# Index heads in pairs on the two halves of TensorE's rows, and bf16 counts in the selection

**Profile.** One profiled execution on the slowest core, in us unless ns is written; L12 is line 12 of the kernel. 1 busy time (PEld: TensorE's weight loads), 2 busy tenths in 40 slices (PEclk: granted clock), 3 DMA queues, 4 the chain that ended last, 5 costly groups with the idle time before them and its releaser, 6 DMA issues.

```text
span 2925.1 us, 55502 instructions
## 1 busy us (share of the span) xinstructions
PE 2817.8 (96%) x22476; PEld 2613.4 (89%) x22476; DVE 1514.7 (52%) x3284; ACT 1050.1 (36%) x1881; POOL 361.3 (12%) x427
## 2 busy tenths in 40 slices
PE   6999999999999999999999999999999999999998
PEld 4999999999777799999999999989987768999997
DVE  1322247887978463222463222588777856532234
ACT  4222224545353242222242222355553523422222
POOL 3000002133043110000010000030421520100000
PEclk8999998999999999999989999999999999899998
DMA  6664434222224325445344444341222233232321
GB/s 232 200 206 126 131 111 118 88 59 66 62 67 137 116 84 170 129 130 172 92 120 135 136 124 138 90 139 52 59 59 76 81 120 113 81 96 81 98 77 65
DMA packets 450452, 324.30 MB, mean 111 GB/s; under 512 B 25113, under 2 KB 403345, under 8 KB 449498
## 3 DMA queue, kind: packets, MB, share of 16 engines
q1 hardware_dynamic: 444858, 296.60, 33.8%
q0 software_dynamic: 5408, 25.17, 2.6%
HBM read 310.48 MB, written 11.24 MB: 110 GB/s over the span
## 4 chain that ended last, share of the span: by engine, by line
PE 78%; DVE 14%; ACT 2%; issue 2%; DMA 2%; POOL 0%; SPq 0%; DVEq 0%; ACTq 0%; POOLq 0%
PE PS L1354 78%; DVE lo_over L2025 1%; DVE score L2559 1%; DVE best L2558 1%; DVE W L2489 1%; DVE score L2549 1%; DVE xT L2116 1%; PE PS L1588 1%; DMA stage<-in_w_in 1%; DVE counting L2296 1%; DVE tmpn L2114 1%; DMA mod_open<-in_mod_w 0%; ACT rv L1226 0%; DVE E L2242 0%; DVE cand L2242 0%
## 5 line engine op out<-in xcount | busy, mean ns | idle before, releaser
L1354 PE MATMUL PS<-h_hi,w_hi 128*128 128x260 f32 (+1 forms) x4000 | 833.7, 290 | 8.7 <-DVE lo_over L2025 5.0
L1354 PE MATMUL PS<-h_lo,w_hi 128*128 128x260 f32 (+1 forms) x4000 | 808.2, 284 | 0.0
L1354 PEld LDWEIGHTS PS<-h_hi,w_hi 128*128 128x128 f32 (+1 forms) x4000 | 618.0, 189 | 53.6 <-issue 42.3
L1354 PEld LDWEIGHTS PS<-h_lo,w_hi 128*128 128x128 f32 (+1 forms) x4000 | 619.1, 189 | 0.0
L1354 PE MATMUL PS<-h_hi,lo_apart 128*128 128x260 f32 x2816 | 567.5, 283 | 0.0
L2025 DVE TENSOR_TENSOR lo_apart<-stage,w_hi 128x1024 fp32r<-128x1024 f32 (+2 forms) x304 | 317.8, 1085 | 275.3 <-ACT w_hi L916 272.1
L1354 PEld LDWEIGHTS PS<-h_hi,lo_apart 128*128 128x128 f32 x2816 | 434.6, 189 | 0.0
L916 ACT ACTIVATE w_hi<-stage 128x1024 fp32r<-128x1024 f32 (+4 forms) x442 | 393.5, 923 | 33.4 <-DMA stage<-in_w_in 15.5
L2168 DVE TENSOR_TENSOR hidf<-sil,PS 128x520 f32<-128x520 f32 x88 | 61.3, 697 | 617.3 <-PE PS L1354 617.3
L1354 PE MATMUL PS<-hid_lo,w_hi 128*128 128x260 f32 x1408 | 283.7, 283 | 0.0
L1354 PE MATMUL PS<-hid_hi,w_hi 128*128 128x260 f32 x1408 | 283.0, 282 | 0.0
(11 more groups left out here) (436 smaller groups left out, 3875.1 us busy)
## 6 DMA issues: line engine op xcount, KB each, us to landing
stage<-in_ffn_in SPq DMA_DIRECT2D x176, 512.0 KB, 4.8
mod_stage<-in_mod_w SPq DMA_DIRECT2D x128, 512.0 KB, 6.4
stage<-in_w_in SPq DMA_DIRECT2D x72, 512.0 KB, 3.9
stage<-in_ffn_out SPq DMA_DIRECT2D x64, 384.0 KB, 3.8
stage<-in_ffn_out SPq DMA_DIRECT2D x64, 320.0 KB, 3.4
mod_open<-in_mod_w SPq DMA_DIRECT2D x16, 512.0 KB, 9.6
stage<-in_w_out SPq DMA_DIRECT2D x16, 512.0 KB, 3.8
x_hold<-xT SPq DMA_DIRECT2D x2, 2080.0 KB, 6.5
```

What stands on the lines that cost most here:

```text
L1354: return nc.tensor.matmul(out, lhsT, rhs, start=start, stop=stop)
```

**Old kernel.**

| | before |
|---|---|
| device time, median of 3 runs | 2925.78 us (2916.49 to 2927.43) |
| span of the profiled execution | 2925.1 us |
| TensorE (PE) busy | 2817.8 us, 96% |
| VectorE (DVE) busy | 1514.7 us, 52% |
| ScalarE (ACT) busy | 1050.1 us, 36% |
| share of the chain that ended last | PE 78%, DVE 14%, ACT 2% |

**Reference program.**

```python
def index_scores(q_idx, w_idx, k_idx):
    s = jnp.einsum('bqhd,bsd->bqhs', q_idx, k_idx)                 # 8 heads, width 64
    return jnp.einsum('bqhs,bqh->bqs', jax.nn.relu(s), w_idx * IDX_SCALE)

u, q, k, v, q_idx, k_idx, w_idx, gate_a, gate_b = jnp.split(h @ w_in, splits, axis=-1)
# prompt: scores masked causally, top-k with k = 128 of 512 keys for each token
# sample: top-k with k = 256 of 2049 keys for each of 8 samples
vals, idx = lax.top_k(scores, topk)
```

**Patch.** Heads are read two at a time: head 2m uses rows 0 to 63 with the key tile `kiT`, head 2m + 1 rows 64 to 127 with `kiD`, and both are issued one behind the other in one hook. A pair starts when the relus of all earlier heads are done; before, a head waited for the relu of the head two before it. The heads are distributed anew over the tiles, and ScalarE's order around the taps of the last gate tile changes with it. The counts are written in bf16 and added with a bf16 copy of `samesample`.

```diff
+    same16 = sb("same16", [P, P], BF16)
...
-    cnt = mix("cnt", [P, 1])
+    cnt = mix("cnt", [P, 2], BF16)
...
-    index_beside = {14: (0, 1), 15: (2, 3, 4), 16: (5, 6, 7), 17: (8, 9, 10), 18: (11, 12), 19: (13, 14, 15),
-                    20: (16, 17), 21: (18, 19), 22: (20, 21), 23: (22, 23)}
+    index_beside = {14: (0,), 15: (1, 2), 16: (3,), 17: (4, 5), 18: (6,), 19: (7,), 20: (8,), 21: (9,), 22: (10,), 23: (11,)}
+
+    def index_heads(g):
+
+        return [n for m in index_beside[g] for n in (2 * m, 2 * m + 1)]
...
             own = Chain(dve, dve_own)
             dve.wait_ge(consts_ready, 1)
+            own(nc.vector.tensor_copy(same16[:], samesample[:]))
...
                     if g == 15:
                         relu_head(2)
+                        relu_head(3)
...
                         else:
-                            relu_head(3)
+                            relu_head(4)
                         taps(t)
                         if t == 3:
-                            relu_head(4)
+                            relu_head(5)
...
-                    for n in index_beside[16 + u]:
+                    for n in index_heads(16 + u):
                         relu_head(n)
...
-                    mm(PS[:, 3, 1, 400:401], samesample[:], cnt[:]).then_inc(tot_ready, 1)
-
-                def index_head(n):
-                    t, h = n // IH + 1, n % IH
-                    if n == 0:
+                    mm(PS[:, 3, 1, 400:401], same16[:], cnt[:, 0:1]).then_inc(tot_ready, 1)
+
+                def index_pair(m):
+                    t = m // (IH // 2) + 1
+                    if m == 0:
                         pe.wait_ge(m_ready, 8)
-                    if n >= 2:
-                        pe.wait_ge(rl_ready, n - 1)
-                    key = kiT if h % 2 == 0 else kiD
-                    rows = slice(HD * (h % 2), HD * (h % 2) + HD)
-                    mm(PS[:, 2, n % 2, 0:(t + 1) * P], qiT[rows, h // 2, t * P:(t + 1) * P], key[rows, 0:(t + 1) * P]).then_inc(idx_done, 1)
+                    else:
+                        pe.wait_ge(rl_ready, 2 * m)
+                    for odd, key in enumerate((kiT, kiD)):
+                        rows = slice(HD * odd, HD * odd + HD)
+                        mm(PS[:, 2, odd, 0:(t + 1) * P], qiT[rows, m % (IH // 2), t * P:(t + 1) * P], key[rows, 0:(t + 1) * P])\
+                            .then_inc(idx_done, 1)
...
-                        for q, n in enumerate(index_beside[g]):
-                            hooks[2 * q] = lambda n=n: index_head(n)
+                        for q, m in enumerate(index_beside[g]):
+                            hooks[4 * q] = lambda m=m: index_pair(m)
...
-                    nc.vector.tensor_scalar(counting[:], S[:], threshold, 0.0, ALU.is_ge, ALU.add, accum_out=cnt[:])\
+                    nc.vector.tensor_scalar(counting[:], S[:], threshold, 0.0, ALU.is_ge, ALU.add, accum_out=cnt[:, 0:1])\
                         .then_inc(cnt_ready, 1)
...
-                        for n in index_beside[g]:
+                        for n in index_heads(g):
                             head_score(n)
```

More of the change, by code:

```diff
@@ L1783, in tensor @@
                     hooks = {3: lambda: count(16 + 2 * u), 7: lambda: count(17 + 2 * u)}
-                    for q, n in enumerate(index_beside[16 + u]):
-                        hooks[2 * q] = lambda n=n: index_head(n)
+                    for q, m in enumerate(index_beside[16 + u]):
+                        hooks[4 * q] = lambda m=m: index_pair(m)
                     if u == 0:
```

**Forecast.** TensorE was taken to bound up to about 734 us, then VectorE to 793.4; new idle less savings delays VectorE's stretch 1.5 to 4.7 us per layer, about 6 over two layers, giving 2931 us, range 2920 to 2942.

**Effect.** The edit hardly moved the run time (+0.48%).

The changed kernel takes 2936.4 us (median of 20 runs, 2924.4 to 2944.4) against 2922.2 us before (20 runs, 2913.1 to 2927.4): a ratio of 1.0048, with a 95% interval of 1.0037 to 1.006. That is slower by about 14 us.

A forecast was written before the change was run, and what follows sets the result against it.

The forecast's parts named there:

- new wait of TensorE: First qk tile: pair 3 needs head 5's relu, queued behind the sixteen taps; TensorE idles about 6 us in each layer.
- the delay of VectorE's long stretch: From the first qk tile's end: VectorE's top-k, bisection and scores start 1.5 to 4.7 us later per layer.
- 2.6 or 0.5 saved ahead of it: Last gate tiles: paired heads and shorter counts bring the last gate count 0.5 to 2.6 us earlier in a layer.
- 1.5 or 0.9 in the first qk tile: First qk tile: one pair in place of three heads gives 0.9 to 1.5 us back.
- The overlap of the halves: Last two gate tiles: three pairs for five heads save 1.4 us if halves overlap fully, otherwise none or a small loss.
- TensorE's savings in the qk tiles buy nothing: From head 10's relu and score to 793.4 us: VectorE bounds, so TensorE work saved there only makes TensorE wait longer.
- The way to the other side: Qk tiles: halves overlap fully, TensorE catches up by the second tile, VectorE's stretch starts no later; about 2918 us.

**Why the prediction was right in direction and short in size.**

- **The main cause of the slowdown is a new wait of TensorE, 5.97 us in each layer, with the half-rate clock behind it.** TensorE's pair 3 (heads 6 and 7), in the first qk tile, needs the relu of head 5. ScalarE does it after the relu of head 4 and the sixteen taps, and the relu of head 4 needs a score that VectorE makes after the last gate count. With only these orders altered, so that the wait is gone and the pairs and bf16 counts stay, the kernel took 2919.2 us against 2936.4; with only the wait put into the kernel before, it took 2945.8 us against 2923.0. The forecast named this wait and put it at about 6 us.
- **The term that was missed is the clock behind the idle time.** The forecast was 2931 us, about 6 us more than before, and the change cost 14. It counted TensorE's idle time and no more. In the 3.9 us behind the wait the granted clock was 0.50, and two products came every 0.43 us, not every 0.24. With the wait filled by matmuls that nobody reads, the clock stayed at 1.00 and the kernel took 2927.6 us. In the traces the slow clock costs 1.75 and 2.72 us in the two layers; timed, the filling gave back 8.8 us.
- **That 2931 lies only 5 us from the measured time is in part luck.** It was reckoned from 2925.8 us, the median of three runs; the median of 20 runs was 2922.2. From there the same 6 us would have given 2928.
- **The delay itself came out at the upper end of the forecast, with the clock in it.** The forecast put the delay of VectorE's long stretch at 1.5 to 4.7 us in each layer (its own terms give 1.9 to 4.6: 6 us of idle time, less 2.6 or 0.5 saved ahead of it, less 1.5 or 0.9 in the first qk tile). From the count of gate tile 13 to the last count the time grew from 94.97 us to 98.84 and 99.79, that is by 3.9 and 4.8 us. With the wait filled, so without the slow clock right behind it, it grew by 2.1 us in each layer, well inside the forecast.
- **The overlap of the halves, left open in the forecast as full or none, is full.** A pair took 0.63 us, as long as one head alone. The page "TensorE: Matmul & The Clock Gate" of the Trainium skill says, in Part 3 under "The mechanism", that matmuls on different rows of the array overlap and start a few ns apart. Here the two started within 0.01 us of each other, so the trace agrees. The saving was real: without the wait the stretch from the count of gate tile 13 to the last count is 3.3 us shorter per layer than before.
- **That TensorE's savings in the qk tiles buy nothing was right, and they even cost a little.** VectorE sets the pace there: from the fourth count in the qk tiles to the last it took 57.4 us before and 56.9 us without the new wait, though TensorE had less to do. TensorE stood 8.5 us in the first layer for VectorE's counting, against 2.9 us before, and the kernel's time was that of before within its interval (0.9971 to 1.0011). What the forecast didn't have is that the longer wait at the last count, 2.15 us, was followed by products at half the rate, in five of six layers of the kernels with pairs; that cost 1.5 us each time. The bf16 counts alone took 2921.9 us, no difference within the interval.
- **The way to the other side didn't come about.** It had the halves overlap fully, which they did, and TensorE catch up by the second qk tile, so that VectorE's stretch starts no later. Instead, counted from gate tile 13, the first qk tile ended 4.1 and 5.0 us later than before in the two layers, and the second pair of the second qk tile waited once more, 0.92 us, for a relu of ScalarE.
- **Open:** of the 14 us the traces place 8.7 in this stretch of the two layers and 1.5 behind the last count of the second. The other 4 us weren't tied to a cause. The traces are of one execution each, and the median granted clock was 0.967 in the 20 runs after and 0.973 in 25 runs of the kernel before; where in the other executions the clock was lower isn't known.

**What to carry to other kernels.**

When work is joined into larger units, look at what the unit needs from the other engines: two heads issued together wait for the later of the two, and an engine that runs in program order brings everything queued ahead of that to the same place. Price an idle gap of TensorE with the clock behind it, from a gap of that kind in the trace, and try throwaway matmuls in it if it can't be removed; here they gave back 8.8 us. In the qk tiles the saving on TensorE, which doesn't set the pace there, came back as a wait; whether it pays once VectorE's work shrinks is a thing that no run here tried.

**What the runs showed of the hardware that was not expected.**

Behind an idle gap of 5.6 to 6.0 us on TensorE the clock was 0.50 for 3.9 to 5.2 us of work. The waits for VectorE's counting of about 2 us differed: in the changed kernel the products behind one of 2.02 us (at 751.35) came every 0.24 us, and behind one of 2.00 us (at 2193.98) and the one of 2.15 us shown above every 0.43 us. In the kernel before no wait for the counting was longer than 0.9 us, and the clock was 1.00 from the count of gate tile 13 to the last count in both layers.

The two passes of an fp32 matmul on one half of the rows interleave with those of the other half: first passes at 701.08 and 701.08, second passes at 701.39 and 701.40 us, so a pair of fp32 heads took the 0.63 us that one head takes.
